# Memory attention: probabilities turned in 32x32 blocks on VectorE and regrouped through DRAM

### Which function is being tuned?

```python
def memory_cross_attention(qx, km, vm):
    B, L = qx.shape[0], qx.shape[1]
    q = qx.reshape(B, L, X_HEADS, X_HEAD_DIM)
    s = jnp.einsum('blhd,bmhd->bhlm', q, km,
                   preferred_element_type=jnp.float32) * (X_HEAD_DIM ** -0.5)
    p = jax.nn.softmax(s, axis=-1).astype(vm.dtype)
    o = jnp.einsum('bhlm,bmhd->blhd', p, vm)
    return o.reshape(B, L, X_WIDTH)
...
    h = rmsnorm(x, g_mix_pre[l])
    z = h @ w_in[l]
    q, k, v, u, qx, gates = jnp.split(z, _IN_SPLITS, axis=-1)
    q = rope(...); k = rope(...)
    y_attn = sliding_window_attention(q, k, v, sinks[l])
    y_ssm = s5_branch(u, ...)
    y_mem = memory_cross_attention(qx, km, vm)
    # gated sum of the three branches, w_out, then a squared-ReLU MLP
```

### Which lines change?

Each 128-token tile of the memory probabilities (4 heads x 256) is turned by one VectorE block transpose as soon as it is normalised, written to DRAM scratch and read back by four DMAs per tile with the blocks regrouped, in place. ScalarE's high part and VectorE's low part are made from what comes back, in SBUF, instead of from PSUM. TensorE's 64 transposes and their 16 events go, as does its wait for all normalised probabilities; a value product now waits for the two low parts. The order of the eight products changes (half of the tokens first, all four heads), and the `xpv` stage keeps 8 events of 24. VectorE's work is reordered so that two normalisations and a block transpose stand ahead of the first weight subtraction.

```diff
-          ("xpv", 24)
+          ("xpv", 8)
...
+        def p_turned(y, q, m):
+            h, hf = q % 4, q // 4
+            v = y[:, 8 * hf:8 * hf + 8, :].rearrange("p (t e) c -> p t (e c)", t=4).rearrange("p t (a n r) -> p n t a r", a=4, n=8)
+            return v[:, 2 * h + m]
...
GpSimd
+            def x_prob_back(t):
+                pool.wait_ge(blocks_out[t % 2], 16 * (t // 2 + 1))
+                src = p_dram[8 + t].rearrange("(a s) (b x) -> b s a x", a=4, b=4)
+                for b in range(4):
+                    g.dma_start(prob_of(t)[32 * b:32 * b + 32, :].rearrange("s (a x) -> s a x", a=4), src[b]).then_inc(xp_back[t // 4], 16)
+            for t in range(8):
+                pool.wait_ge(blocks_turned, t + 1)
+                g.dma_start(p_dram[8 + t], blocks[:, t % 2, :]).then_inc(blocks_out[t % 2], 16)
+                if t:
+                    x_prob_back(t - 1)
+            x_prob_back(7)
...
ScalarE
             def p_hi_of(q):
+                if q in (0, 4):
+                    act.wait_ge(xp_back[q // 4], 16 * 16)
+                if q == 0:
+                    for h in range(2):
+                        act.wait_ge(blocks_out[h], 64)
+                if q >= 2:
+                    wait_full(act, FIRST["xpv"] + q - 2)
                 for m in range(2):
-                    n = FIRST["xpv"] + pv_event(q, m)
-                    wait_full(act, n)
-                    A.activation(pT_hi[:, q % 2, m, :], banks[n % 8][:, :], ACT.Copy).then_inc(p_high, 1)
+                    A.activation(pT_hi[:, q % 2, m, :].rearrange("p (t a r) -> p t a r", t=4, a=4), p_turned(prob, q, m), ACT.Copy).then_inc(p_high, 1)
...
VectorE
-            prep_lo(dve, U_Q + 1)
-            for e in range(8):
+            for e in range(16):
+                if e == 2:
+                    prep_lo(dve, U_Q + 1)
+                if e == 8:
+                    prep_lo(dve, U_Q + 2)
                 x_normalise(e)
-            prep_lo(dve, U_Q + 2)
-            for e in range(8, 16):
-                x_normalise(e)
...
+                if e % 2:
+                    t = e // 2
+                    dve.wait_ge(x_prob, e + 1)
+                    if t >= 2:
+                        dve.wait_ge(blocks_out[t % 2], 16 * (t // 2))
+                    V.transpose(blocks[:, t % 2, :].rearrange("p (b t r) -> p t b r", b=4, t=8),
+                                prob_of(t).rearrange("p (t b s) -> p t b s", t=8, b=4)).then_inc(blocks_turned, 1)
...
             def p_low_of(q):
+                if q in (0, 4):
+                    dve.wait_ge(xp_back[q // 4], 16 * 16)
                 for m in range(2):
-                    n = FIRST["xpv"] + pv_event(q, m)
-                    dve.wait_ge(p_high, 2 * q + m + 1)
-                    V.tensor_tensor(p_low(q, m), banks[n % 8][:, :].rearrange("p (t c) -> p t c", t=4),
-                                    pT_hi[:, q % 2, m, :].rearrange("p (t c) -> p t c", t=4).bitcast(f32), sub).then_inc(bank_free[n % 8], 1)
+                    dve.wait_ge(p_high, 1 + 2 * q + m + 1)
+                    V.tensor_tensor(p_turned(prob_low, q, m), p_turned(prob, q, m),
+                                    pT_hi[:, q % 2, m, :].rearrange("p (t a r) -> p t a r", t=4, a=4).bitcast(f32), sub).then_inc(p_lo, 1)
...
TensorE
-            pe.wait_ge(x_prob, 16)
-            def x_transposes(q):
-                h, hf = q // 2, q % 2
-                for m in range(2):
-                    c = (h % 2) * 256 + m * P
-                    transposes(FIRST["xpv"] + pv_event(q, m), [prob[:, 2 * (4 * hf + t) + h // 2, c:c + P] for t in range(4)])
-            x_transposes(0)
             project(U_KV, FIRST["kv"], range(3, 4))
             for q in range(8):
-                if q < 7:
-                    x_transposes(q + 1)
...
+                pe.wait_ge(p_lo, 1 + 2 * q + 2)
```

More of the change, by code:

```diff
@@ L42 @@
 U_GATE = [9, 12, 13] + list(range(14, 23))
-STAGES = [("front", 26), ("qx", 12), ("spar", 1), ("xsc", 16), ("q", 8), ("kv", 4), ("xpv", 24), ("ssc0", 8), ("g0", 4), ("vwin", 4),
+STAGES = [("front", 26), ("qx", 12), ("spar", 1), ("xsc", 16), ("q", 8), ("kv", 4), ("xpv", 8), ("ssc0", 8), ("g0", 4), ("vwin", 4),
           ("ssc1", 8), ("u", 8), ("g1", 4), ("g2", 4), ("spc", 2), ("spv", 8), ("s5a0", 2), ("g3", 4),
@@ L104 @@
 ROPE = [0, 2, 4, 6, 8, 1, 3, 5, 7, 9]
[L107 to L111, removed]
 LAST_DOWN = [(0, 0), (1, 0), (2, 0), (0, 1), (1, 1), (2, 1)] + [(t, s) for t in range(3, 8) for s in range(2)]
@@ L269, in hybrid_layer @@
         y_slots = [yst2[:, 0, :], yst2[:, 1, :]] + [xs[:, h, :, :].rearrange("p r n -> p (r n)") for h in range(2)]
-        def p_low(q, m):
-            h, hf = q // 2, q % 2
-            c = (h % 2) * 256 + m * P
-            return prob_low[:, 8 * hf + h // 2:8 * hf + h // 2 + 7:2, c:c + P]
+        def p_turned(y, q, m):
+            h, hf = q % 4, q // 4
+            v = y[:, 8 * hf:8 * hf + 8, :].rearrange("p (t e) c -> p t (e c)", t=4).rearrange("p t (a n r) -> p n t a r", a=4, n=8)
+            return v[:, 2 * h + m]
         xtile = lambda idx: xst[:, idx % 9, :] if idx % 9 < 5 else tok[:, (idx % 9 - 5) * D:(idx % 9 - 4) * D]
@@ L290, in hybrid_layer @@
         sload = scr[0:NPAIR, 0, 0:384].rearrange("p (a x) -> p a x", a=3)
-        p_dram = nc.dram_tensor("prob_scratch", (8, P, L), f32, kind="Internal").ap()
+        p_dram = nc.dram_tensor("prob_scratch", (16, P, L), f32, kind="Internal").ap()
         x_dram = nc.dram_tensor("x_blocks_scratch", (4, P, 2, 512), f32, kind="Internal").ap()
@@ L318, in hybrid_layer @@
         x_exp, x_prob = sem("x_exp"), sem("x_prob")
-        vm_high, vm_low, p_high = sem("vm_high"), sem("vm_low"), sem("p_high")
+        p_high, p_lo = sem("p_high"), sem("p_lo")
+        xp_back = [sem(f"xp_back{h}") for h in range(2)]
         s_prob, sink_arg, sink_exp = sem("s_prob"), sem("sink_arg"), sem("sink_exp")
@@ L322, in hybrid_layer @@
         y_sent = [sem(f"y_sent{s}") for s in range(4)]
-        x_turned, x_out, x_back_in = sem("x_turned"), sem("x_out"), sem("x_back_in")
+        x_out, x_back_in = sem("x_out"), sem("x_back_in")
         blocks_turned, blocks_out, p_back = sem("blocks_turned"), [sem(f"blocks_out{s}") for s in range(2)], sem("p_back")
@@ L686, in gates_out @@
                     g.dma_start(g_dram[b, d, :, h * 512:h * 512 + 512], scr[:, gp % 2, :]).then_inc(g_sent[gp % 2], 16)
+            def x_prob_back(t):
[9 more added lines that the diff above has]
+            x_prob_back(7)
             for q in range(8):
-                wait_taken(pool, FIRST["xpv"] + pv_event(q, 2))
-                g.dma_start(y_dram[1, q // 2, :, (q % 2) * 512:(q % 2) * 512 + 512], yst2[:, q % 2, :]).then_inc(y_sent[q % 2], 16)
+                wait_taken(pool, FIRST["xpv"] + q)
+                g.dma_start(y_dram[1, q % 4, :, (q // 4) * 512:(q // 4) * 512 + 512], yst2[:, q % 2, :]).then_inc(y_sent[q % 2], 16)
             gates_out(0)
@@ L703, in blocks_back @@
             def blocks_back(q):
-                pool.wait_ge(blocks_out[q % 2], 16 * (q // 2 + 1))
+                pool.wait_ge(blocks_out[q % 2], 64 + 16 * (q // 2 + 1))
                 src = p_dram[q].rearrange("(a s) (b x) -> b s a x", a=4, b=4)
@@ L710, in _ @@
             for q in range(8):
-                pool.wait_ge(blocks_turned, q + 1)
+                pool.wait_ge(blocks_turned, 8 + q + 1)
                 g.dma_start(p_dram[q], blocks[:, q % 2, :]).then_inc(blocks_out[q % 2], 16)
@@ L718, in x_blocks_out @@
             def x_blocks_out(r):
-                pool.wait_ge(x_turned, r + 1)
+                pool.wait_ge(blocks_turned, 16 + r + 1)
                 for h in range(2):
@@ L954, in _ @@
                 A.activation(prob[:, e, :], prob[:, e, :], ACT.Exp).then_inc(x_exp, 1)
-            A.activation(vm_hi[:, :, :], vm[:, :, :], ACT.Copy).then_inc(vm_high, 1)
+            A.activation(vm_hi[:, :, :], vm[:, :, :], ACT.Copy).then_inc(p_high, 1)
             def turn(i):
@@ L1007, in _ @@
                     act.wait_ge(y_sent[q % 2], 16 * (q // 2))
-                copy_out(FIRST["xpv"] + pv_event(q, 2), yst2[:, q % 2, :])
+                copy_out(FIRST["xpv"] + q, yst2[:, q % 2, :])
             turn(8)
@@ L1512, in x_normalise @@
                 V.tensor_tensor(pe2, pe2, d2.unsqueeze(2).to_broadcast([P, 2, MEM]), mul).then_inc(x_prob, 1)
-            prep_lo(dve, U_Q + 1)
-            for e in range(8):
-                x_normalise(e)
-            prep_lo(dve, U_Q + 2)
-            for e in range(8, 16):
-                x_normalise(e)
-            dve.wait_ge(vm_high, 1)
-            V.tensor_tensor(vm_lo[:, :, :], vm[:, :, :], vm_hi[:, :, :].bitcast(f32), sub).then_inc(vm_low, 1)
+            for e in range(16):
[3 more added lines that the diff above has]
+                    prep_lo(dve, U_Q + 2)
+                x_normalise(e)
+                if e % 2:
[5 more added lines that the diff above has]
```

(28 more changed lines are left out.)

### What does the profiler show before the change?

How to read it: one execution, slowest core, us unless ns; L and a number is a source line. 1 busy time by engine, 2 the same in 40 slices (tenths; PEclk the granted TensorE clock), 3 DMA queues, 4 the chain that set the end, 5 groups by cost and what they waited for, 6 DMA issues and landing times. The chain is left out here.

```text
span 1442.7 us, 18521 instructions
## 1 busy us (share of the span) xinstructions
PE 1427.1 (99%) x7078; PEld 1187.3 (82%) x7078; DVE 1049.7 (73%) x1727; ACT 524.5 (36%) x654; POOL 219.4 (15%) x352
## 2 busy tenths in 40 slices
PE   8999999999999999999999999999999999999997
PEld 7888888878888888888888888788888888888886
DVE  6768768965854636356756769797979796979877
ACT  4445854231211353311333432433333343434334
POOL 0000013431111031001000304202010202011112
PEclk9999999999999999999999999999999999999999
DMA  9301124954134287224433346936463727364545
GB/s 336 74 30 59 57 91 138 292 205 149 55 125 142 81 261 266 103 82 152 156 114 94 118 162 212 305 122 188 124 214 116 233 88 236 112 200 140 164 152 117
DMA packets 133555, 218.68 MB, mean 152 GB/s; under 512 B 22408, under 2 KB 73648, under 8 KB 133488
## 3 DMA queue, kind: packets, MB, share of 16 engines
q0 software_dynamic: 50272, 130.85, 29.3%
q1 hardware_dynamic: 83200, 86.92, 18.9%
q10 hardware_dynamic: 16, 0.00, 0.0%
HBM read 171.34 MB, written 46.40 MB: 151 GB/s over the span
## 5 line engine op out<-in xcount | busy, mean ns | idle before, releaser
L2160 PE MATMUL bank<-hThi,whi 128*128 128x512 f32 x800 | 313.9, 392 | 0.1
L2160 PE MATMUL bank<-hThi,wlo 128*128 128x512 f32 x800 | 311.4, 389 | 0.0
L2160 PE MATMUL bank<-hTlo,whi 128*128 128x512 f32 x800 | 311.4, 389 | 0.0
L2160 PEld LDWEIGHTS bank<-hThi,whi 128*128 128x128 f32 x800 | 150.2, 188 | 32.4 <-issue 1.2
L2160 PEld LDWEIGHTS bank<-hThi,wlo 128*128 128x128 f32 x800 | 150.2, 188 | 31.3
L2160 PEld LDWEIGHTS bank<-hTlo,whi 128*128 128x128 f32 x800 | 150.2, 188 | 30.7
L1217 ACT ACTIVATE whi<-raw 128x1024 fp32r<-128x1024 f32 x91 | 95.3, 1055 | 184.8 <-DVE raw L1967 95.6
L1957 DVE TENSOR_TENSOR wlo<-raw,whi 128x1024 fp32r<-128x1024 f32 x91 | 110.9, 1219 | 33.9 <-ACT whi L1217 33.9
L2543 PE MATMUL bank<-hThi,whi 128*128 128x512 f32 x336 | 130.8, 389 | 1.4 <-DMA hTlo<-h_scratch 1.4
L2543 PE MATMUL bank<-hTlo,whi 128*128 128x512 f32 x336 | 130.7, 389 | 0.0
L2543 PE MATMUL bank<-hThi,wlo 128*128 128x512 f32 x336 | 130.7, 389 | 0.0
(11 more groups left out here) (405 smaller groups left out, 2582.4 us busy)
## 6 DMA issues: line engine op xcount, KB each, us to landing
hThi<-h_scratch POOLq DMA_DIRECT2D x42, 512.0 KB, 4.8
hTlo<-h_scratch POOLq DMA_DIRECT2D x42, 512.0 KB, 5.8
raw<-in_w_in_dram SPq DMA_DIRECT2D x34, 512.0 KB, 6.5
raw<-in_w_up_dram SPq DMA_DIRECT2D x32, 512.0 KB, 4.2
raw<-in_w_down_dram SPq DMA_DIRECT2D x32, 512.0 KB, 4.5
gate_scratch<-scr POOLq DMA_DIRECT2D x48, 256.0 KB, 3.0
tok<-gate_scratch POOLq DMA_DIRECT2D x24, 512.0 KB, 4.1
yhi<-h_scratch POOLq DMA_DIRECT2D x14, 512.0 KB, 5.2
```

What stands on the lines that cost most here:

```text
L2160: ins = T.matmul(dst, lhs(k)[p], rhs(k)[q], start=start and k == 0 and i == 0, stop=stop and k == kt - 1 and i == 2)
```

### How long did it take before?

| | before |
|---|---|
| median of 3 runs, us | 1444.65 (1444.15 to 1446.75) |
| profiled execution: time / span, us | 1444.45 / 1442.7 |
| granted TensorE clock | 0.999 |
| TensorE matmul busy, us | 1427.1 (99%) |
| VectorE busy, us | 1049.7 (73%) |
| ScalarE busy, us | 524.5 (36%) |
| GpSimd busy, us | 219.4 (15%) |
| DMA moved | 218.68 MB, mean 152 GB/s |

### What did the forecast say?

The prediction took TensorE to bound the kernel: 8.3 us saved would give 1436.4, but they go into waits with about 3.3 us on top, so 1448 us, 8 in 10 between 1441 and 1452.

### What happened to the run time?

About level: a run takes 0.27% more time than it did.

| | before | changed |
|---|---|---|
| median, us (14 runs each) | 1444.72 (1443.95 to 1448.08) | 1449.01 (1447.61 to 1450.96) |
| ratio, 95% interval | | 1.0027 (1.0019 to 1.0035) |
| span of the profiled execution, us | 1442.7 | 1447.2 |
| granted TensorE clock | 0.999 | 0.996 |
| stage length, us | 40.48 | 44.67 |

The change makes the kernel 4.3 us slower. "Stage length" is read from the two traces between marks that both have: ScalarE's copy of the last q piece (it starts at 145.99 before, 146.85 changed) and TensorE's first window score (186.47 and 191.52). It leaves out the 0.86 us by which the two executions already differ at the first mark. The stage grew by 4.19 us, so nearly all of the difference arises here. From the first window score to the end the two executions took 1256.2 us before and 1255.7 changed.

What follows compares the result with a forecast made beforehand.

Steps and rivals of the forecast that it cites:

- The 64 transposes are worth 8.3 us if what replaces them is always ready.: TensorE's transposes of the memory probabilities: removal would save 8.3 us, giving 1436.4, if replacements were always ready; it expected not.
- Rotary work some 6.5 us later, first high part behind the rotary copies, first product late.: VectorE and ScalarE before the value products: block transposes take 10.0 us; first product ends near 172.4, second near 176.7.
- The DRAM round trip should be back by then.: Memory probabilities' way through DRAM: expected to be back by the time of the first value products.
- The ring about 2.0 us a block, plus 1.3 for semaphores.: Later value products: two high-part buffers set about 2.0 us a block; six blocks end near 188.7, plus 1.3 for semaphores.
- The way to 1440: Strongest way to a time not slower: ScalarE's copies less late, first product unwaiting, 1.7 us a block, stage end near 182.
- the sum: Forecast for the value stage: the 8.3 us saved go into waits, and about 3.3 us come on top, giving 1448.
- 3.3 us on top: End of the value stage: 188.7 plus 1.3 for semaphores, against 186.6 before, so about 3.3 us slower.
- Behind that stage nothing makes it up.: After the value stage: no lost time is regained, since TensorE is busy throughout.

### Why was the prediction right?

**Main cause.** The kernel became 4.3 us slower (1449.01 against 1444.72 us, ratio 1.0027, 1.0019 to 1.0035) because VectorE's eight new block transposes, 10.0 us, stand ahead of rotary work on which ScalarE's queue, and so the first value products, depend. Added alone to the kernel before, they took the ratio to 1.0021 and the value stage from 40.48 to 43.80 us. (The stage is timed from ScalarE's copy of the last q piece, the first mark, to TensorE's first window score.) Leaving them out of the changed kernel took the ratio back to 0.9997 and the stage from 44.67 to 41.25. The 64 transposes taken from TensorE gave next to nothing back, since they had filled time in which it would have waited.

**"The 64 transposes are worth 8.3 us if what replaces them is always ready."** What replaces them was not ready, and the prediction said so. What the runs add is how little the transposes were worth. With VectorE's added work in place, the stage takes 43.80 us with them and 43.97 or 44.67 without. Without that work it takes 40.48 with them and 41.25 without. TensorE read 99% busy, yet its transposes filled time in which it would have waited for ScalarE and VectorE. The kernel before hinted at it: ScalarE, which copies each product out of PSUM and makes the high parts, idled only 0.7 us in each block of 2.25 us.

```profile
177.90 0.60 ACT L884 ACTIVATE yst<-bank 128x512 f32<-128x512 f32 x1 [0.68 <-PE bank L2160]
...
180.15 0.60 ACT L884 ACTIVATE yst<-bank 128x512 f32<-128x512 f32 x1 [0.68 <-PE bank L2160]
```

The Trainium skill (Perfetto Trace Analysis, Identifying the Most-Contended Engine) says that the busy share of matmuls is not a good measure of how close TensorE is to its roofline, since its instructions are pipelined. This trace adds another reason to distrust it: at 99% busy, 8.3 us less work gave no time, because the engines that feed TensorE were nearly as slow.

**"Rotary work some 6.5 us later, first high part behind the rotary copies, first product late."** Right to a few tenths. The profiled execution of the changed kernel was already 0.86 us late at the q projection, ahead of anything that the change touches; with that taken off, VectorE's first rotary step is 6.5 us later (152.69 against 145.33), ScalarE's rotary copies end at 166.7 (166.6 was said), and the first product starts at 170.9; an end at 172.4 was forecast, which with 1.4 us of products is a start at 171.0. The second starts at 175.1, behind two more rotary copies; 175.3 follows from the end that was forecast.

**"The DRAM round trip should be back by then."** Right: with nothing sent to DRAM or read back the kernel took 1449.37 us, and the stage 44.69 against 44.67.

**"The ring about 2.0 us a block, plus 1.3 for semaphores."** The ring is the loop through two buffers of the high part: product, copy out, high part, low part, product. The mechanism was right, the size a little off. Two blocks of the changed kernel take 4.27 us, 2.13 each, where TensorE alone would need 1.4 and where the kernel before took 2.25 with the transposes in between. So TensorE was relieved of 1.03 us a block and the pace gained 0.12. With ScalarE's 0.6 us copy taken out of the ring, two blocks took 3.72 us and the stage 43.08. The way to 1440 that the forecast named as strongest (first product without a wait, a ring of 1.7 us) did not come about: the first product waited 3.2 us, and the ring was 2.13.

**What the sum lacked.** The granted clock. After the pauses it fell to 1.2 GHz for some 6 us in one execution and some 3 in another, and matmuls of 512 columns stood 0.43 us apart instead of 0.23. Part of that lay inside the next wait. With TensorE kept busy through its two long waits by extra matmuls, the clock held, and from the second product to the fourth it took 4.29 us, against 5.46 and 4.78 in two executions of the changed kernel: the slow clock cost 1.2 and 0.5 us. The forecast of 3.3 us on top had 1.3 for semaphores, which no row gave; it stood in for this and for the ring's longer period, and that it fitted was in part luck. The stage grew by 4.2 us in one execution and 3.5 in another.

**"Behind that stage nothing makes it up."** No gain shows: from the first window score to the end the kernel before took 1256.2 us, the changed one 1255.7 and 1258.4 in two executions.

**Where the stage's time went.** The first product started 24.92 us after the first mark, 1.67 later than before (23.25). The second followed 4.15 us after it, 1.70 more than before (2.45). From there to the first window score it took 15.60 us in one execution and 14.91 in another, against 14.78. So the late start of two products makes 3.4 us of the loss, the slow clock accounts for the rest, and the later blocks gained next to nothing from being relieved of their transposes (14.52 us with the clock held). With the block transposes added alone the same three lengths were 24.97, 4.04 and 14.79.

Counted on TensorE, from the projection's last matmul to the first window score it took 23.34 us (168.18 to 191.52). Its 48 products at 0.2265 us are 10.9. Five pauses between products, beyond a matmul's step, are 8.7 (3.4, 2.0 and three of 1.1). The slow clock adds 2.2, of which a part stands where TensorE would have waited. The last 1.5 are what is left, in the first and last steps of each product. Before, the same stretch took 18.25 us (168.22 to 186.47): the products and 7.3 us more, nearly all of it transposes, with no pause but one of 0.36.

Left open: how much of the 8.3 us could be had. Even without the block transposes the second product waited 2.44 us behind two rotary copies; to move those out of ScalarE's queue ahead of the second block wasn't tried.

### What carries over to other kernels?

Work taken from the busiest engine pays only up to the pace of the chain that feeds it. Before counting it, remove it in thought and time the feeding ring, here product, copy, high part, low part, product, by its own rows. Work put on an engine that shows idle time is not free either (VectorE was 73% busy here): what counts is which queue stands behind it, and whether the next engine alternates with it on a few buffers.

### What did the runs show of the hardware?

The granted TensorE clock fell to half around pauses in otherwise dense work. Where it fell differed between two executions of the same kernel. In one execution of the changed kernel it fell after a pause of 3.2 us and some 0.6 us of matmuls at full speed, and the windows from 172 us on show 0.53 and 0.62. In the other, after a pause just as long, the first product ran at full speed throughout; the clock fell only after a second pause of 2.5 us and some 0.8 us of matmuls, and 172 to 176 shows 0.96 and 176 to 180 shows 0.61. Without the block transposes it was down at the first matmul behind a pause of 2.4 us. In the kernel before with the block transposes added, with two pauses of 1.5 us, it stayed at 1.00 in the one execution that was profiled. The Trainium skill (TensorE: Matmul & The Clock Gate, Part 1) gives the same two levels, and 426.7 ns between starts for 512 columns at the lower one; the 0.43 us of this trace agree. Of the warm-up at a kernel's start it says that the point of change varies from run to run; here, in the middle of a kernel, it did too.

A 32x32 block transpose of 128x1024 f32 took VectorE 1246 ns, and eight 128x128 transposes on TensorE 1.03 us: for the same data VectorE took 10.0 us and TensorE 8.3, and VectorE's result still had to be regrouped through DRAM.
